# A two-layer mLSTM, Fourier and pooling block on eight cores: the order of K, V and the Fourier branch is turned round

**Profile.** One profiled execution on the slowest core, in us unless ns is written; L12 is line 12 of the kernel. 1 busy time (PEld: TensorE's weight loads), 2 busy tenths in 40 slices (PEclk: granted clock), 3 DMA queues, 4 the chain that ended last, 5 costly groups with the idle time before them and its releaser, 6 DMA issues.

```text
span 1004.8 us, 13668 instructions; the slowest of 8 cores (998.9 to 1004.8 us)
## 1 busy us (share of the span) xinstructions
PE 885.0 (88%) x5034; PEld 761.4 (76%) x5034; DVE 527.8 (53%) x612; ACT 313.6 (31%) x413; POOL 292.1 (29%) x180
## 2 busy tenths in 40 slices
PE   4562989999989999999999899798797798789996
PEld 2220779999889898999999587585594598769963
DVE  4421674552675514615123777877688765468102
ACT  7411542332311252222236317135155132221001
POOL 3300341222100306312263724726516433400000
PEclk9785769999979999999999999999999998889998
DMA  7352822212311117340646014123133159959950
GB/s 245 120 158 85 263 80 74 69 57 89 128 66 43 44 65 129 55 86 32 235 153 186 21 43 149 62 84 127 63 99 129 52 182 253 316 157 294 296 186 21
DMA packets 44249, 125.47 MB, mean 125 GB/s; under 512 B 11720, under 2 KB 15688, under 8 KB 43928
## 3 DMA queue, kind: packets, MB, share of 16 engines
q1 hardware_dynamic: 35288, 119.82, 37.3%
q10 hardware_dynamic: 8896, 4.78, 3.1%
HBM read 114.76 MB, written 9.83 MB: 124 GB/s over the span
## 4 chain that ended last, share of the span: by engine, by line
PE 61%; DVE 11%; DMA 8%; SPq 5%; ACT 5%; DVEq 4%; issue 3%; POOL 1%; ACTq 1%; POOLq 0%
PE ps L827 14%; PE ps L828 14%; PE ps L829 14%; PE ps L1197 6%; DMA ada<-in_ada_w 4%; PE ps L1105 3%; DVE acc L1597 3%; SPq L577 3%; PE ps L1227 3%; DMA st_scratch<-st 2%; SPq L585 2%; DVEq L1929 2%; PE ps L1112 2%; PE ps L916 2%; PE ps L1210 1%
## 5 line engine op out<-in xcount | busy, mean ns | idle before, releaser
L460 POOL TENSOR_TENSOR w_lo<-w_raw,w_hi 128x1024 fp32r<-128x1024 f32 x73 | 181.6, 2493 | 364.7 <-ACT w_hi L1244 360.6
L1105 PE MATMUL ps<-p_buf,v_tok 128*128 128x368 f32 (+7 forms) x320 | 77.2, 387 | 31.3 <-DVEq L2004 31.1
L1105 PEld LDWEIGHTS ps<-p_buf,v_tok 128*128 128x128 f32 x320 | 53.3, 193 | 61.5 <-issue 47.4
L1244 ACT ACTIVATE w_hi<-w_raw 128x1024 fp32r<-128x1024 f32 x73 | 75.9, 1053 | 53.4 <-DMA w_raw<-in_tiles 41.4
L827 PE MATMUL ps<-w_hi,h_hi 128*128 128x256 f32 x320 | 92.1, 288 | 0.0
L828 PE MATMUL ps<-w_lo,h_hi 128*128 128x256 f32 x320 | 91.7, 287 | 0.0
L829 PE MATMUL ps<-w_hi,h_lo 128*128 128x256 f32 x320 | 91.6, 286 | 0.0
L827 PE MATMUL ps<-hw,w_hi 128*128 128x368 f32 (+1 forms) x256 | 88.4, 345 | 0.6 <-issue 0.5
L828 PE MATMUL ps<-hw,w_hi 128*128 128x368 f32 (+1 forms) x256 | 85.9, 335 | 0.0
L829 PE MATMUL ps<-hw,w_lo 128*128 128x368 f32 (+1 forms) x256 | 85.7, 335 | 0.0
L827 PE MATMUL ps<-h_hi,w_hi 128*128 128x512 f32 (+1 forms) x216 | 76.6, 355 | 0.0
(11 more groups left out here) (276 smaller groups left out, 1893.0 us busy)
## 6 DMA issues: line engine op xcount, KB each, us to landing
w_raw<-in_tiles SPq DMA_DIRECT2D x73, 512.0 KB, 4.1
w_two<-in_tiles SPq DMA_DIRECT2D x28, 1024.0 KB, 6.2
ada<-in_ada_w SPq DMA_DIRECT2D x32, 512.0 KB, 5.0
ada_buf<-in_ada_w SPq DMA_DIRECT2D x16, 512.0 KB, 16.1
x_raw<-in_x_tok SPq DMA_DIRECT2D x8, 512.0 KB, 11.7
hw<-hw_scratch SPq DMA_DIRECT2D x2, 1600.0 KB, 9.0
st_scratch<-st SPq DMA_DIRECT2D x16, 184.0 KB
v_raw<-st_scratch SPq DMA_DIRECT2D x5, 512.0 KB, 8.1
```

Source lines behind the costliest of these rows:

```text
L460: return eng.tensor_tensor(w_lo[s][:], w_raw[s][:], w_hi[s][:].bitcast(F32), ALU.subtract).then_inc(w_low, 1)
L1105: ins = pe.matmul(ps[2 + d][:, m, a:b], v_tok[h][:, j, m * P:(m + 1) * P], p_buf[n % PB][:, at_:at_ + b - a], start=(j == 0), stop=(j == N ...
L1244: act.activation(w_hi[SLOT[n]][:], w_raw[SLOT[n]][:], ACT.Copy).then_inc(w_high, 1)
```

**Timings so far.**

| what | before |
|---|---|
| median of 2 runs | 1015.88 us (1005.47 to 1026.29) |
| profiled execution: its own time, span | 1006.34 us, 1004.8 us |
| TensorE, VectorE, ScalarE, GpSimd busy | 885.0, 527.8, 313.6, 292.1 us |
| first `wu` product starts, last one starts | 147.7, 234.3 us |
| 0 to 25 us: TensorE busy, DMA share, GB/s | 9.97 us, 0.79, 245 |
| 25 to 100 us: TensorE busy | 13.77 + 15.63 + 6.36 us |
| 240 to 560 us (K and V): TensorE, VectorE, ScalarE busy | 316.22, 131.81, 102.52 us |
| 640 to 840 us (attention): TensorE, VectorE, ScalarE busy | 175.03, 154.11, 70.89 us |

**Computes.**

```python
mod_x = silu(c) @ ada_w[l] + ada_b[l]                  # 1024 x 3072 per layer
shift_x, scale_x, gate_x = split(mod_x, 3)
hx = rmsnorm(x, norm_g[l]) * (1 + scale_x) + shift_x   # the same for ctx with c_ctx
p = h @ win                                            # q, k, v, o, z_a, u_b, z_b and 16 gate columns
qk = silu(short_conv(p[..., :2 * D_A], conv_qk))
g = p[..., 5 * D_A + 2 * D_B:] + gate_b                # log input and log forget gates, two directions
h_c, h_x = mlstm_bidir(qkv_c, gates_c, qkv_x, gates_x) # decays exp(b_t - b_s + i_s - m_t), masked by direction

def _fourier_mix(u, fw):
    ug = u.reshape(B, T, N_GROUPS_B, GROUP_B)
    y = jnp.fft.fft2(ug, axes=(1, 3), norm='ortho').real
    return jnp.einsum('btgc,gcd->btgd', y, fw).reshape(B, T, D_B)

y_b = _fourier_mix(u_b, fw) * silu(z_b)
y = concatenate([y_a, y_b]) @ wout
x = x + gate_x * y
```

**Change tried.**

- The start loads x, both first modulation parts, and then weights in one stream. The first DFT step, its second step and the modulation products are single float32 products in place of split ones. The spill's DMAs are issued by ScalarE.
- K and V come first, heads in the order 2, 3, 0, 1. The first head's K is taken k by k as the modulated input comes; its V tiles carry the 16 gate columns (272 columns in place of 256); the second DFT step stands between the V products, and its result is spilled and read back before the Fourier branch. K and V of the first two heads are spilled and read back.
- The Fourier branch stands behind `zb`. For a real transform the channel c and 256 - c are folded: `wa` holds the weights of channels 0 to 127 and `wb` those of 255 down to 129; their sum goes with the real part and their difference with the imaginary part of the window, one product chain each. Channel 128 of all groups is one further tile, `e`. The mix has half the terms.
- ScalarE takes the exponentials straight from the gate rows with the column as bias; VectorE sets only the diagonal block of 46 columns.
- All 32 later modulation blocks are summed between the steps of K and V. The window's high and low parts stay in SBUF.

```diff
+KV_ORDER = (2, 3, 0, 1)
+FIRST, SECOND = KV_ORDER[:2]
+K_ORDER = [2 * h + i for h in KV_ORDER for i in range(2)]
+GATES = 4 * HEADS
+VG = DH + GATES
+VG_K = 3
+VG_FROM = range(0, NCH, 2)
...
-    t = [("wu", m) for m in range(KB)] + [("gates",)]
-    for h in range(HEADS):
-        t += [("k", 2 * h), ("k", 2 * h + 1), ("v", h, 0), ("v", h, 1)]
+    t = []
+    for h in KV_ORDER:
+        t += [("k", 2 * h), ("k", 2 * h + 1)]
+        t += [("vg", h, i) for i in range(3)] if h == FIRST else [("v", h, i) for i in range(2)]
     t += [("zb", m) for m in range(KB)]
+    t += [("e",)] + [(n, g) for g in range(GROUPS) for n in ("wa", "wb")]
...
-        jobs_a = [("st2", g) for g in G_ORDER[0:3]] + [("shift",), ("st2", G_ORDER[3]), ("mods",)]
-        jobs_a += [("st2", g) for g in G_ORDER[4:]]
-        jobs_f = [("cf", 0), ("wu", 0), ("wu", 1), ("wu", 2), ("yb", 0), ("cf", 1), ("wu", 3), ("wu", 4), ("yb", 1), ("cf", 2), ("wu", 5),
-                  ("wu", 6), ("yb", 2), ("cf", 3), ("wu", 7), ("gx",), ("gc",), ("yb", 3)]
+        jobs_a = [("kx", 2 * FIRST), ("kc", 2 * FIRST), ("kx", 2 * FIRST + 1), ("kc", 2 * FIRST + 1)]
+        for n in range(len(VG_FROM)):
+            jobs_a += [("st2", n), ("v", FIRST, n)]
+        jobs_a += [("st2", FG - 1), ("gx",), ("gc",)]
+        for at_h, h in list(enumerate(KV_ORDER))[1:]:
+            for i in range(2):
+                jobs_a += [("kx", 2 * h + i), ("kc", 2 * h + i)]
+                if at_h == 2 and i == 0:
+                    jobs_a += [("cols", 0), ("cols", 1), ("cols", 2)]
+                if (at_h, i) in ((2, 1), (3, 0)):
+                    jobs_a += [("mod2", at_h - 2)]
+            for n in range(3):
+                if at_h == 2:
+                    jobs_a += [("trw", n)]
+                jobs_a += [("v", h, n)]
+            if at_h == 2:
+                jobs_a += [("trw", 3)]
+        jobs_a += [("rows",)]
+        jobs_a += [("zb", 0), ("mod2", 2), ("g1",)] + [("zb", i) for i in range(1, GROUPS)]
+        jobs_f = [("cf", 0), ("cf", 1), ("e",)]
+        for g in range(GROUPS):
+            jobs_f += [("wu", g, 0), ("wu", g, 1)]
+            jobs_f += [("yb", g - 1)] if g else []
+            jobs_f += [("cf", g + 1)] if 0 < g < GROUPS - 1 else []
+        jobs_f += [("yb", GROUPS - 1)]
         jobs_a += jobs_f
...
+            loaded, more = [0], [0]
+            sp.dma_start(vec[:], vec_in).then_inc(c_vec, 16)
+            sp.dma_start(ident[:], tab_ident).then_inc(c_ident, 16)
+            load_x(0)
+            sp.dma_start(tab1[:], tab1_in).then_inc(c_tab1, 16)
+            load_ada(0)
+            for i in range(1, KB):
+                load_x(i)
+                load_ada(i)
+            load_x(NCX)
+            load_ada(KB)
+            load_x(NCX + 1)
+            for n in range(KB + 1, 2 * KB):
+                load_ada(n)
+            sp.dma_start(tab2[:], tab2_in).then_inc(c_tab2, 16)
+            for i in range(RING):
+                sp.wait_ge(ada_used, 2 * i + 2)
+                load_to(i)
+            for i in range(3):
+                sp.wait_ge(st1_spilled[i], 32 * len(range(i, NCX, 3)))
+            for g in range(3):
+                load_spilled(g)
...
+            for g in range(FG):
+                spill_xh(g)
+                if g + 3 < FG:
+                    load_spilled(g + 3)
...
+            load_to(TI[("v", SECOND, 1)])
+            more_to(2)
+            load_to(TI[("k", K_ORDER[4])])
+            more_to(4)
...
+                        ins = pe.matmul(pair[0:DFT_M, half, :], tab1[:, i, :], x_raw[i][:, c], start=True, stop=True)
...
+            def first_keys():
+                dst = [RA.take(pe, (n, m)) for m in (2 * FIRST, 2 * FIRST + 1) for n in ("kx", "kc")]
+                s = [weights(("k", 2 * FIRST + i)) for i in range(2)]
+                for k in range(KB):
+                    pe.wait_ge(h_low, k + 1)
+                    c = slice(k * P, (k + 1) * P)
+                    for i in range(2):
+                        for half in range(2):
+                            ins = three(dst[2 * i][:, half, :], w_hi[s[i]][:, c], w_lo[s[i]][:, c], of_x(half)[0](k),
+                                        of_x(half)[1](k), k == 0, k == KB - 1)
+                        ins = three(dst[2 * i + 1][:, 0, 0:TC], w_hi[s[i]][:, c], w_lo[s[i]][:, c], of_ctx[0](k),
+                                    of_ctx[1](k), k == 0, k == KB - 1)
...
+            def second_step(g):
+                pair = RA.take(pe, ("st2", g))
+                pe.wait_ge(vst_landed[g % 3], 16 * (g // 3 + 1))
+                for k in range(KB):
+                    ins = pe.matmul(pair[:, k // 4, (k % 4) * P:(k % 4 + 1) * P], v_raw[g % 3][:, k * P:(k + 1) * P], tab2[:],
+                                    start=True, stop=True)
+                ins.then_inc(RA.done, 1)
+            def first_values(n):
+                pair = RA.take(pe, ("v", FIRST, n))
+                tiles_ = (VG_FROM[n], VG_FROM[n] + 1)
+                for i in range(3):
+                    s = weights(("vg", FIRST, i))
+                    for tt in tiles_:
+                        t = slice(tt * P, (tt + 1) * P)
+                        for k in range(VG_K * i, min(VG_K * i + VG_K, KB)):
+                            c = slice(k % VG_K * VG, (k % VG_K + 1) * VG)
+                            ins = three(pair[:, tt % 2, 0:VG], h_hi[:, k, t], h_lo[:, k, t], w_hi[s][:, c], w_lo[s][:, c],
+                                        k == 0, k == KB - 1)
...
+            def exponentials(h, j):
+                n = h * NCH + j
+                buf = p_buf[n % PB]
+                if n >= PB:
+                    act.wait_ge(pv_done, n - PB + 1)
+                    act.wait_ge(p_added, n - PB + 1)
+                for d, (a, b, at_) in enumerate(ranges(j)):
+                    if j >= NCC and d == 0:
+                        a, at_ = a + DIAG, at_ + DIAG
+                    elif j >= NCC:
+                        b -= DIAG
+                    if b > a:
+                        ins = act.activation(buf[:, at_:at_ + b - a], g_bc[:, d, a:b], ACT.Exp, scale=-1.0,
+                                             bias=cols[:, 0, j, HEADS * d + h:HEADS * d + h + 1])
+                if j >= NCC:
+                    act.wait_ge(diag_set, h * NCX + j - NCC + 1)
+                    both = buf[:].rearrange("p (d t) -> p d t", d=2)[:, :, 0:DIAG]
+                    ins = act.activation(both, both, ACT.Exp, scale=-1.0)
+                ins.then_inc(e_exp, 1)
...
-            def exponent(h, j):
+            def diagonal(h, j):
...
-                for d, (a, b, at_) in enumerate(ranges(j)):
-                    dst, src = p_buf[n % PB][:, at_:at_ + b - a], g_bc[:, d, a:b]
-                    col = cols[:, 0, j, 4 * d + h:4 * d + h + 1]
-                    if j < NCC:
-                        dve.tensor_scalar(dst, src, col, 0.0, ALU.subtract, ALU.max)
-                    else:
-                        mk = mkf[:, 0:b - a] if d == 0 else mkb[:, NW - (b - a):NW]
-                        dve.scalar_tensor_tensor(dst, src, col, mk, ALU.subtract, ALU.max)
-                dve.drain().then_inc(e_set, 1)
+                a = DIAG * (j - NCC)
+                for d in range(2):
+                    dve.scalar_tensor_tensor(p_buf[n % PB][:, d * NW:d * NW + DIAG], g_bc[:, d, a:a + DIAG],
+                                             cols[:, 0, j, HEADS * d + h:HEADS * d + h + 1], mkd[:, d, :], ALU.subtract, ALU.max)
+                dve.drain().then_inc(diag_set, 1)
...
+            def fold(g):
+                a, b = (w_raw[SLOT[TI[(n, g)]]] for n in ("wa", "wb"))
+                for n in ("wa", "wb"):
+                    dve.wait_ge(w_landed[SLOT[TI[(n, g)]]], 16 * LOADS[TI[(n, g)]])
+                dve.tensor_tensor(a[:], a[:], b[:], ALU.add)
+                dve.drain()
+                dve.scalar_tensor_tensor(b[:], b[:], -2.0, a[:], ALU.mult, ALU.add).then_inc(w_folded, 1)
+            def fold_low(g):
+                for n in ("wa", "wb"):
+                    low_part(dve, TI[(n, g)]).then_inc(f_low, 1)
...
+            ada_more(0, 2)
             conv(2)
+            ada_more(2, 4)
...
+            for n in range(NWT):
+                w_gain(n)
+                ada_more(12 + n, 13 + n)
+                w_low_of(n)
+            ada_more(16, 22)
             conv(6)
+            mod2(1)
+            ada_more(22, 26)
             conv(7)
+            ada_more(26, 32)
```

More of the change, by code:

```diff
@@ L147, in program @@
     LOADS = [b // RING + 1 for b in range(len(TILES))]
+    FOLDED = [t[0] in ("wa", "wb") for t in TILES]
+    LOWS = [sum(not f for f in FOLDED[:b + 1]) for b in range(len(TILES))]
     LATE = late_tiles()
@@ L219, in program @@
[L219 to L233, removed]
@@ new lines, in program @@
+        k_t = [k_all[h % 2] for h in range(HEADS)]
+        v_tok = [v_all[h % 2] for h in range(HEADS)]
+        r = Region(KVB, W1)
+        x_raw = [r(f"x_raw{i}", [P, D]) for i in range(NCH)]
```

(219 more changed lines are left out.)

1439 lines of the change are left out of this document (636 added, 803 removed).

**Outcome.** Run time went down by 12.8%.

The changed kernel takes 877.02 us (median of 11 runs, 876.18 to 878.68) against 1014.1 us (median of 10, 1005.04 to 1044.87). The ratio is 0.8724, with a 95% interval of 0.8714 to 0.8734. In some executions the cores of one half of the chip, or of both, show a lowered clock and take longer: the ratio leaves these out, so it is not the ratio of the two medians, and the first four experiments compare only cores whose clock was not lowered. The profiled execution took 877.12 us, its span is 875.6 us.

The account below looks back on a forecast made before the run. TensorE bounds the kernel from the first Fourier projections on, a chain ahead of them. The 857.1 us behind the start fall to 793.7; plus 76 start, plus 12 stalls, minus 6 weight waits: 876 us, range 842 to 915.

Parts of the forecast that it names:

- the counts of TensorE's products behind the start: Fourier branch: window products 384 to 216, -28.2 us; mix 96 to 48, -8.1; second Fourier step 96 records, +10.4.
- The spill then lies behind K.: Start: with K first, the spill, whose last write took 21.82 us to land, no longer stands ahead of the dense products.
- The forecast of 76 us for the first K product: Start: first dense K product at 76 us, from about 14 MB of loads (58 us) and TensorE's 41 us plus transposes.
- The start's rate: Start: 26 blocks of 512 KB and the table, about 14 MB, load in 58 us at the first window's 245 GB/s.
- The Fourier stage, forecast -39.8 us: Fourier projections and mix: fewer window products -28.2 us, half the mix -8.1, halved coefficients -3.5.
- K and V, forecast +25.4 us: K and V of all heads: second Fourier step +10.4 us, gate columns about +3, new stalls 12.
- The term for new stalls: K and V: 12 us added for new stalls of TensorE.
- The strongest rival: K and V: VectorE's fixed order costs TensorE over 130 us, kernel ends at 1000 us; within 2% 0.03, slower 0.01.
- The attention, forecast -23 us: Attention: of TensorE's 31.1 us wait for VectorE's weighting, 23 go as exponents' ranges and modulation sums leave VectorE.
- The end, forecast -6 us: Output projection at the end: TensorE waits 6 us less for weights.

Follow-up runs that it names:

- the first four experiments: Kernel before with padded spill (42 us shorter); changed kernel with writes cut (41 longer), second DFT step ahead of K (6 longer), exponents on VectorE (6.6 and 14.2 longer).

**Why the time came out as predicted, and where the reasons were wrong.**

The forecast was 876 us, with a range of 842 to 915; 877.0 us was measured. The direction and the range held, and so did the counts of TensorE's products behind the start. One reason was wrong, and four sizes were off with opposite signs.

**The main cause.** The largest single part of the measured 129 us, about 42 us, comes from the first DFT step's spill, whose writes went from 46 to 48 rows of 4 KB. The kernel before with this padding alone was 39.5 to 44.6 us shorter, core by core, and its Fourier branch started at 106.3 in place of 145.5 us. The changed kernel with its writes cut into 46 and 2 rows again was 37 to 48 us longer, with twice as many writes to issue, an estimated 6 us of ScalarE's time. So the width is worth about as much in the new order as in the old one.

46 rows ran at 50 GB/s and 12.3% of the 16 DMA engines, that is, on two. By the Trainium skill, page "DMA: Bandwidth & Descriptors", section "Why a DMA increments its semaphore by 16 and not by 1", a DMA runs on the largest number of engines up to 16 that divides the slowest dimension of both sides: 2 for 46 rows, 16 for 48. The trace agrees for 46 with 12.3%. For 48 no row here counts the engines of one write, but with the padding alone the stretch with the spill moved its 10.5 MB at 88% of the 16 engines in place of 40%.

The other parts, by runs and traces:

- The rest of the start's 74.6 us is some 33. The second DFT step behind K moves K about 22 us forward, of which 13 to 22 us, core by core, come back behind it, so that it is worth about 6. About 11 us, the one stream and the single float32 products, are what is left by subtraction and were not tried.
- 13.8 us are the gates' own projection and 28 us the folded Fourier stage (33 by the fastest core read). Both are read from the traces; no run took them out alone.
- 29.6 us are the attention (exponents 9.5, modulation sums 15.7 by the runs).
- 15.3 us are the output projection (11 to 14 with the same core before and after; 8.8 by the run without the later modulation's loads).
- K and V gave 31 us back, 18 of them with the second step.

**"The spill then lies behind K."** This step failed. The prediction saw that a write took 21.82 us to land and took that as the price of a place in the order, which K first would avoid. It did not ask why 184 KB take 21.82 us: sixteen such writes at 50 GB/s take 16 x 3.8 = 60 us, an estimate, and the last one stands behind the others and behind what the loads have on the same two engines. With K first and the spill cut into 46 and 2 rows again, the first K product came at 114.8 us in place of 71.6, and the kernel was 37 to 48 us longer. The narrow writes hold the three buffers of the first step's result, the issuing engine and so the whole start, whatever stands behind. And with the second DFT step put back ahead of K, but wide writes, the kernel was 6 us longer in the mean of four cores; K started 22 us later, and on one of the four all of it had come back when the attention began. The forecast of 76 us for the first K product (73.1 measured) was summed from the loads' bytes and TensorE's products, with no term for the spill. It came out because of the padding, which the prediction did not weigh: that is luck.

**The start's rate.** It was put at 58 us for 14 MB at 245 GB/s; the last modulation tile landed at 60.9 us (issued 36.89, 24.02 us to land). Until then the engines moved 295 GB/s, some 18 MB: the rate and the bytes, the spill's 3 MB among them, were both put too low, and the two errors cancel. The 12 us behind it are the turn of the rows, shift, gain and the first split.

**The Fourier stage, forecast -39.8 us, measured -28.** The count of products was right; what was missing are short waits, which cost twice. TensorE waited 5.1 us there, 4.1 for the low parts of weights and 1.0 for that of a projection, and after such a wait it ran at the lower clock. The chain of waits of the profiled core after, around the first of them (start, length, what):

```profile
356.98 6.90 DMA w_raw<-in_tiles
363.96 1.07 ACT w_hi L1202
365.17 2.36 POOL w_lo L463
367.66 0.41 PE ps L764
...
369.24 0.24 PE ps L766
369.48 0.31 PE ps L764
...
372.24 0.31 PE ps L764
372.80 0.17 PE ps L766
```

A split product of 368 columns steps by 0.17 us, and by 0.31 us from 369.4 to 372.6: the granted clock of 368 to 373 us was 0.66, a mean of its two levels, 2.4 and 1.2 GHz. A wait of 2.1 us cost about 1.5 us more behind it, ten products at 0.14. The same happened from 396.6 to 400 us. Some 4 us of this term stay unassigned. On another core of the same run, core 3, the three waits were 2.8 us in all, the granted clock of the stage was 1.00 in place of 0.97, and the stage took 118 us in place of 123.6.

**K and V, forecast +25.4 us, measured +31.** The term for new stalls was 12 us; the two new waits are 10.2 and 6.2 us. The first has a chain of its own: the spill of the second head's V took 14.0 us to land, the window's x, loaded into that room, another 14.3. The chain of the profiled core after, 205 to 262 us:

```profile
212.87 14.04 DMA v_scratch<-v_tok
...
229.50 14.29 DMA win_raw<-in_win_tok
```

The strongest rival, a K and V stage in which TensorE loses over 130 us behind VectorE's fixed order, did not come: VectorE was busy for 163 of its 271 us.

**The attention, forecast -23 us, measured -29.6.** Both reasons given, exponents and sums leaving VectorE, are real. With the exponents alone put back the attention was 9.5 us longer; with the sums alone left out of the kernel before it was 15.7 us shorter. About 4 us are left over.

**The end, forecast -6 us, measured -15.3.** The term was mis-sized. The later modulation's loads of 512 KB stood among the weights' loads of the output projection; with sums and loads out of the kernel before it was 8.8 us faster than with the sums alone out, and TensorE's waits for the low parts of the weights in this stage fell from 8.3 to 10.4 us, by core, to between none and 4.5. The pair of cores adds to the 15.3: with the same core before and after it is 11 to 14 us, so the miss is 5 to 8 us and not 9.3.

The forecast was thus near by luck as to its last digits: the errors of the stages, -2.9, +5.7, +11.8, -6.6, -9.3 and +0.9 us, cancel.

**What to carry to other kernels.**

When a transfer is slow, ask for its rate and for the share of the DMA engines before you reorder work around it: 184 KB that move at 50 GB/s and a share of 0.12 are on two engines, and two rows of padding for each half of the result were worth 42 us of about 1001. A small transfer in a ring of few buffers sets the pace of all that shares its buffers and its issuing engine, so moving its reader back does not hide it. Modulation sums or loads of no hurry belong where both VectorE and the queue have room: leaving the attention and the output projection was worth about 16 and 9 us.

**What the runs showed of the hardware.**

- A DMA of 46 rows of 4 KB ran at 12.3% of the 16 engines and 48 to 58 GB/s; one of 48 rows landed in 7.4 us in the median, among loads that together moved some 300 GB/s.
- A sequencer that issues DMAs on busy engines is itself held: ScalarE's stood 5.5, 6.1 and 6.9 us in single issues of the narrow spill and did no work of its own meanwhile.
- After an idle time of 2.1 us TensorE's products went on at full rate for 1.6 us, and then ran at half rate (0.31 against 0.17 us) for 3.2 us.
- A product's record is longer than its step: 331 ns each for 368 columns, one every 170 ns. Sums of the groups' mean times count such work about twice; steps from the chain or a window of one group do not.
